# A decoder layer on eight cores: two weight chunks of the FFN loaded as 120 rows and 8 rows

**Trace summary.** How to read it: one execution, slowest core, us unless ns; L and a number is a source line. 1 busy time by engine, 2 the same in 40 slices (tenths; PEclk the granted TensorE clock), 3 DMA queues, 4 the chain that set the end, 5 groups by cost and what they waited for, 6 DMA issues and landing times.

```text
span 647.6 us, 6305 instructions; the slowest of 8 cores (644.4 to 647.6 us)
## 1 busy us (share of the span) xinstructions
PE 538.7 (83%) x2660; PEld 265.4 (41%) x2660; DVE 171.6 (26%) x290; ACT 169.3 (26%) x249; POOL 2.6 (0%) x13
## 2 busy tenths in 40 slices
PE   3999999999999999999999986656666676666665
PEld 3867666545685788633333321111111111111111
DVE  3896788533534622022100000000000000000002
ACT  4773987646426534211000000000000000000001
POOL 1000000000000000000000000000000000000000
PEclk9999999999999999999999999999999999999999
DMA  8999986799999999999999999999999999999992
GB/s 247 340 334 342 339 284 194 232 288 331 344 340 344 342 328 335 320 336 343 335 340 343 339 341 337 338 340 346 335 343 334 343 343 342 334 343 341 333 338 103
DMA packets 29725, 208.12 MB, mean 321 GB/s; under 512 B 3696, under 2 KB 3712, under 8 KB 4864
## 3 DMA queue, kind: packets, MB, share of 16 engines
q1 hardware_dynamic: 29120, 207.12, 94.7%
q10 hardware_dynamic: 576, 0.59, 0.3%
HBM read 207.17 MB, written 0.52 MB: 321 GB/s over the span
## 4 chain that ended last, share of the span: by engine, by line
PE 51%; DMA 44%; DVE 2%; ACT 2%; issue 0%; DVEq 0%; SPq 0%; ACTq 0%
DMA ring<-w_down 16%; DMA late<-w_in_ffn 11%; DMA ring<-w_in_ffn 9%; PE z_ps L720 7%; PE z_ps L437 5%; PE z_ps L438 5%; PE z_ps L439 5%; DMA late<-w_down 5%; PE bank L501 4%; PE bank L605 4%; PE bank L437 3%; PE bank L720 3%; PE bank L439 3%; PE bank L438 3%; PE bank L594 3%; PE bank L480 2%
## 5 line engine op out<-in xcount | busy, mean ns | idle before, releaser
L720 PE MATMUL z_ps<-ring,own 128*64 128x512 f32 x400 | 94.6, 602 | 35.5 <-DMA ring<-w_in_ffn 35.5
L720 PEld LDWEIGHTS z_ps<-ring,own 128*64 128x64 f32 x400 | 25.9, 137 | 100.1 <-DMA ring<-w_in_ffn 57.3
L720 PE MATMUL z_ps<-late,own 128*64 128x512 f32 x200 | 47.4, 601 | 13.7 <-DMA late<-w_in_ffn 13.7
L437 PE MATMUL z_ps<-act,wx_hi 128*128 128x512 f32 x96 | 40.1, 417 | 9.9 <-DVE act L1075 9.9
L1043 ACT ACTIVATE silu_sb<-z_ps 128x256 f32<-128x256 f32 x6 | 2.3, 384 | 174.5 <-PE z_ps L508 174.5
L605 PE MATMUL bank<-ring,h_sb 128*64 128x512 f32 x128 | 30.7, 602 | 16.6 <-DMA ring<-w_down 16.6
L605 PE MATMUL bank<-late,h_sb 128*64 128x512 f32 x136 | 32.3, 601 | 13.0 <-DMA late<-w_down 12.1
L1043 ACT ACTIVATE silu_sb<-bank 128x256 f32<-128x256 f32 x5 | 1.9, 384 | 153.4 <-PE bank L508 153.4
L438 PE MATMUL z_ps<-act,wx_hi 128*128 128x512 f32 x96 | 38.1, 397 | 0.0
L439 PE MATMUL z_ps<-act,wx_lo 128*128 128x512 f32 x96 | 38.1, 397 | 0.0
L1416 DVE TENSOR_SCALAR q_sb<-z_ps,stat 128x512 f32<-128x512 f32 x10 | 7.5, 750 | 96.1 <-PE z_ps L720 96.1
(11 more groups left out here) (220 smaller groups left out, 791.4 us busy)
## 6 DMA issues: line engine op xcount, KB each, us to landing
ring<-w_in_ffn SPq DMA_DIRECT2D x56, 1024.0 KB, 32.8
late<-w_in_ffn SPq DMA_DIRECT2D x26, 1024.0 KB, 32.9
late<-w_down SPq DMA_DIRECT2D x17, 1024.0 KB, 33.5
ring<-w_down SPq DMA_DIRECT2D x16, 1024.0 KB, 33.5
ring<-w_out_rows SPq DMA_DIRECT2D x11, 1024.0 KB, 11.2
wide<-w_down SPq DMA_DIRECT2D x10, 1024.0 KB, 34.3
ring<-w_q SPq DMA_DIRECT2D x8, 1024.0 KB, 28.4
ring<-w_g SPq DMA_DIRECT2D x8, 1024.0 KB, 16.9
```

Of the source, the lines that this page charges most:

```text
L437: pe.matmul(ps, lh, rh, start=start, stop=False, skip_group_check=shared)
L720: mm = pe.matmul(ps[hp * OWN:(hp + 1) * OWN, :], lhs[:, kt, :], chunk("gu", 8 * i + n)[:, at:at + NC], start=first and kt == 0, stop=last ...
```

**Old kernel.**

- median of 3 runs: 648.93 us
- the profiled execution's own time: 649.36 us
- its span, slowest core (core 1): 647.6 us
- spans of the 8 cores: 644.4 to 647.6 us
- PE busy: 538.7 us (83%)
- DVE, ACT busy: 171.6 us, 169.3 us (26% each)
- moved by DMA: 208.12 MB, mean 321 GB/s
- chain that ended last: PE 51%, DMA 44%

**Computes.**

```python
D_MODEL, SEQ = 2048, 512
D_FF = -(-8 * D_MODEL // (3 * 256)) * 256        # 5632

def swiglu_ffn(hn, w_gate, w_up, w_down):
    return (jax.nn.silu(hn @ w_gate) * (hn @ w_up)) @ w_down

def reference(...):
    ...
        hn = rmsnorm(x, pre_ffn_norm[l])
        f = swiglu_ffn(hn, w_ffn_gate[l], w_ffn_up[l], w_ffn_down[l])
        x = x + rmsnorm(f, post_ffn_norm[l])
    return x
```

**Modification.** Chunks 36 and 60 of the gate and up weights are loaded by two transfers: rows 0 to 119, and rows 120 to 127. Both raise the slot's semaphore by 16, so the planner counts two uses of the slot for them.

```diff
@@ -111,6 +111,8 @@
     IN_BETWEEN = ("out", 2)
+
+    FIFTEEN = (("gu", 36), ("gu", 60))
@@ -351,7 +353,7 @@
             s = fixed[key] if key in fixed else free_at.index(min(free_at))
-            uses[s] += 1
+            uses[s] += 2 if key in FIFTEEN else 1
             place[key] = (s, 16 * uses[s])
@@ -417,6 +419,10 @@
                     sp.dma_start(slots[s][:, 0:half], src[:, 0:half]).then_inc(last_half, 16)
                     sp.dma_start(slots[s][:, half:], src[:, half:]).then_inc(loaded[s], 16)
+                elif key in FIFTEEN:
+                    rows = P - P // 16
+                    sp.dma_start(slots[s][0:rows, :], src[0:rows, :]).then_inc(loaded[s], 16)
+                    sp.dma_start(slots[s][rows:, :], src[rows:, :]).then_inc(loaded[s], 16)
                 else:
                     sp.dma_start(slots[s], src).then_inc(loaded[s], 16)
```

**Forecast.** Weight transfers were taken to bound the FFN; 6.1 us off the last engine, less the next engine's lag and 0.4 to 0.8 us for extra rows, left about 1 us gained: 648.0 us, between 646.2 and 649.9.

**After the run.** Slower: a run takes 0.84% more time than it did.

The changed kernel takes 654.23 us (median of 6 runs, 652.35 to 655.75); the kernel before, run beside it, 648.66 us. The ratio is 1.0084, with a 95% interval of 1.0070 to 1.0097: about 5.5 us slower, where 1 us less was forecast. Times here are medians of all runs; in some runs of any of these kernels one die is slower, and the ratios leave those runs out.

The account below looks back on a forecast made before the run.

Parts of the forecast that it names:

- the transfers bind the kernel in the FFN: FFN, 460 to 540 us: transfer engines busy at 0.99 and 1.00, 338 and 343 GB/s, so no engine has slack.
- a chunk counts only with its slowest engine: Weight stream: a chunk counts as landed only when the slowest of the 16 engines has brought its rows.
- the change takes 64 KB twice from one engine: The two changed chunks: the last engine is spared 64 KB twice, 3.0 us each.
- what an engine is spared or given costs only its bytes at 21 KB per us: Weight stream: at 340 GB/s over 16 engines, one moves 21 KB per us; spared and added bytes were priced so.
- 6.1 us in all: Two changed chunks: time taken off the last engine, 3.0 us for each 64 KB.
- 0.8 us for each of those: Time added to each of eight other engines if they take two each of the 16 left rows of 8 KB.
- the last engine might be the laggard: End of stream: if so, it moves from 639 to 637.4 us plus 0.4 to 0.8, about 1 us gained.
- The strongest way to the slower side: Laggard is another engine that gets extra rows: nothing gained, 0.8 us added, 649.7 us; slower had chance 0.11 overall.
- another core might take the slowest one's place: Cores' ends, 644.4 to 647.6 us: another core can become slowest before the whole gain is made.

**Why the prediction was wrong.**

The main cause of the 5.5 us: a transfer of 120 rows, put between transfers of 128 rows, disturbs the whole stream of weights while it is on its way. On the slowest core the rate falls from about 340 GB/s to between 199 and 254 GB/s for some 8 us, twice, with the engines still shown as busy. Packets of 8 KB then take about twice their usual 0.31 us, those of the unchanged chunks too: on core 2 the median was 0.594 us and 204 of 205 packets in 8 us were slow, where the changed chunk has 128. That the 120-row transfers do it was shown by loading them alone, without the 8 rows: 5.5 us slower than the kernel before, as much as the whole change. That it is the grouping of the rows was shown by 64 + 64 rows (6.8 us slower), 126 + 2 rows (ratio 1.0080) and eight times 16 rows (1.0048), while two transfers that both had all 128 rows were no slower (0.9982), and 8-row pieces with rows of 4 KB on top of whole chunks changed nothing (0.9999). That it is not the addresses read was shown by a pair: whole chunks that read very different addresses took the time of before (1.0003), and 64 + 64 rows stayed slow with other addresses to read (1.0098).

Point by point:

- That the transfers bind the kernel in the FFN was right. The DMA share was 0.99 to 1.00, and what the slowest core lost there came out at the end, where PE's last full chunk began 6.2 us later. That a chunk counts only with its slowest engine agrees with the packet records: before, on core 1, the one engine still at that chunk closed its share at 636.77 us, and PE began with it at 637.16 us, 0.4 us later.
- That the change takes 64 KB twice from one engine agrees with the packets: 14 more, those of 15 + 8 engines for each of the two chunks. That it is the last engine was taken as given; no run shows it.
- That what an engine is spared or given costs only its bytes at 21 KB per us was the step that failed. The prediction's sum ran "6.1 us in all" off the last engine and "0.8 us for each of those" that get the rest, at an unchanged rate. In its place the runs showed a rate that fell for the engines together: 3.9 us of the stream lost in the two dips of the slowest core, where the rate of 340 GB/s had been taken as given.
- That the last engine might be the laggard, so that 1 us would be gained, could not be seen. After the change one engine works alone from 642 us until after 645 us on the slowest core, where it had been 637.4 to 639 us: the engines stand further apart. Which engine it is no view of the trace tells, so whether the last engine was the laggard stays open.
- The strongest way to the slower side, the laggard being another engine, was priced at 0.8 us more. The loss came another way: 64 + 64 rows, where no engine is left out and there is no small piece, lost 6.8 us.
- That another core might take the slowest one's place held. Core 5 took core 1's. In the profiled executions the spans of the cores spread over 3.2 us before and 9.3 us after; in the other five executions of the changed kernel they spread over 3.3 to 6.7 us. Core 7 ended at 643.8 us, below every core of the profile before; in it the first dip was one slice of 225 GB/s followed by 381 and 422. The metric takes the core that loses most, and which one that is changes: core 7, the fastest in this execution, was the slowest in two of the other five.

The granted clock is not behind it. The slowest core of the profile after has 0.987, the fastest 0.991, and the two are 9.3 us apart.

How the grouping slows the stream is only partly shown. Theory A in its wide form is the author's supposition: an engine that gets other rows in one chunk would write where another engine still writes its usual ones. It fits that every kernel with whole chunks cut by rows was slow (1.0048 to 1.0105) and those whose transfers all had 128 rows were not (0.9982 and 1.0003), that unchanged chunks were slowed too, and that a packet took 0.594 us instead of 0.309 us, as if two engines took turns. But no view shows which rows or which places of SBUF an engine writes. The narrower form, in which only the engines of one transfer meet in step, fell with its own forecasts: 126 rows, for which it had no dip, were as slow (1.0080), and 16-row transfers, for which the author had reckoned with 107 GB/s, had 227 to 246 GB/s in the first dip of their slowest core. No run shows the count of places behind that 107 GB/s, nor the 9 neighbouring rows of each engine behind the absence of a dip. Since the trace has no number of the engine with a packet, the meeting itself was not seen, and another cause that slows every transfer of fewer than 128 rows together with its neighbours stays open. A chunk made slow without neighbours of 128 rows (all chunks regrouped) was not tried.

**What to carry to other kernels.**

Where a stream of 128-row transfers binds, keep every load at all 128 rows, and cut it by columns if it has to be cut: that was free (0.9982), while each chunk cut by rows lost 1.6 to 3.4 us here (half of 3.1 to 6.8 us). Balancing bytes over engines by another grouping of rows cost 5.5 us here, where 1 us was hoped for; let a run show that the rate is unchanged before relying on it. A mean DMA share near 1 does not prove that the rate is kept: it was 0.99 here at 338 GB/s and at 310 GB/s. Read GB/s beside it in slices as long as one chunk is on its way.

**What the runs showed of the hardware.**

- A single 1 MB chunk in another row grouping takes a core's rate from about 340 GB/s down for about 8 us, far longer than the 3.1 us that 1 MB takes at 340 GB/s. In the worst slice of 4 us it was between 170 and 264 GB/s, over both dips, all 8 cores and the six kernels that had them, while the share of busy time stayed at 0.93 to 1.07.
- In the ordinary stream most packets of 8 KB take 0.309 us; in the dips of core 2 the median was 0.594 us, and the packets of neighbouring, unchanged chunks were slowed too.
- After a dip the rate of the slowest core was 397 to 412 GB/s for a slice of 4 us, and up to 428 GB/s on another, above the usual 340. So 340 GB/s is not what the 16 engines of one core can do at most: 16 packets of 8 KB every 0.309 us are 424 GB/s. What makes some packets longer in the ordinary stream (58 of 335 over 0.45 us), and not after a dip, is not shown.
- Reads that overlap, 128 rows of 8 KB at a distance of 4.5 KB, ran at 332 to 352 GB/s (core 7, at the times of the dips), about the rate of rows that lie 9 KB apart.
